# K's rotary tables kept in SBUF, four buffers for rotated rows, a split first weight load, and SyncE's reloads of Q and V rows two steps later

### Which function is being tuned?

```python
qa = _rope(qa.reshape(b, s, A_HEADS, HEAD_DIM), pos)
ka = _rope(ka.reshape(b, s, A_HEADS, HEAD_DIM), pos)
...
parts = []
for _, d in DILATED_CONFIGS:                      
    m, den, o = _band_partial(_dilate(qa[:, :, :, None], d), _dilate(ka, d), _dilate(va, d))
    parts.append((_undilate(m, b, s, d), _undilate(den, b, s, d), _undilate(o, b, s, d)))
oa = _merge(parts)
...
mix = jnp.concatenate([oa.reshape(b, s, A_W).astype(x.dtype) * jax.nn.silu(ga),
                       ob.reshape(b, s, B_W).astype(x.dtype) * jax.nn.silu(gb)], axis=-1)
out = jnp.einsum('bse,ed->bsd', mix, w_o)
return _layer_norm(ALPHA * x + out, ln_g, ln_b)
```

### What does the change do?

The eight K tables of mixer A get a buffer of their own (2 KB per partition) and come in with two DMAs at the start, tiles 0 and 1 first, tiles 2 to 7 once the first xT tile is in; mixer B keeps the two small buffers. Rotated Q tiles of mixer A go through four buffers instead of two. The first weights wA[0] come in with two DMAs: three quarters after xT tile 0, the gate columns after tile 3. For head pairs 1 and 2 (Q) and 1 to 3 (V), the wait of SyncE for the rows written to HBM and the loads back into SBUF move to two steps after the unit; the stores stay where they were.

```diff
+    ktabA = place(6144, [128, 8, 2, 4, 8], F32)
-    rot = [place(134144 + 1024 * i, [128, 512], BF16) for i in range(2)]
+    rot = [place(o, [128, 512], BF16) for o in (134144, 135168, 138240, 139264)]
...
-    rbuf = {u: n % 2 for n, u in enumerate(ROPEU)}
+    rbuf = {u: u[2] % (4 if u[0] == "RQ" else 2) for u in ROPEU}
...
@@ def dve_unit(e, u):
-            if n >= 2:
-                e.wait_ge(m_rst[n % 2].sem, m_rst[n % 2].at[u] - 16)
-                if not isb and T - 2 < 4:
-                    e.wait_ge(m_un.sem, m_un.at[("QN", 0, T - 2, 0)])
+            if isb and T >= 2:
+                e.wait_ge(m_rstb[T % 2].sem, m_rstb[T % 2].at[u] - 16)
+            elif not isb and T >= 4:
+                e.wait_ge(m_rst[T % 4].sem, m_rst[T % 4].at[u] - 16)
+                e.wait_ge(m_un.sem, m_un.at[("QN", 0, T - 4, 0)])
...
-            tab = ktab[kbuf[u]]
+            tab = ktab[kbuf[u]] if kind == "BK" else ktabA[:, T]
...
-            e.wait_ge(m.sem, m.at[u])
+            if kind == "BK":
+                e.wait_ge(m_kt[kbuf[u]].sem, m_kt[kbuf[u]].at[u])
+            elif j == 0 and T in (0, 2):
+                e.wait_ge(m_kta[T // 2].sem, 16)
...
@@ def pool_main(e):
+            if t in (0, 3):
+                cols, m = (slice(384, 512), m_wg0) if t else (slice(0, 384), m_wA[0])
+                e.dma_start(out=wA[0][:, :, cols], in_=d_wA[0].rearrange("p (k f) -> p k f", k=8)[:, :, cols]).then_inc(m.sem, 16)
             if t == 0:
-                e.dma_start(out=wA[0], in_=d_wA[0].rearrange("p (k f) -> p k f", k=8)).then_inc(m_wA[0].sem, 16)
...
@@ def sp_unit(e, u):
-            e.wait_ge(m_q3.sem, m_q3.at[(j, 4 + H)])
-            for h in range(2):
-                src = t_rot.rearrange("(x h f) t -> h x f t", x=2, h=8)[2 * j + h][:, :, hsl]
-                e.dma_start(out=QT[64 * h:64 * h + 16, hsl], in_=src).then_inc(m_rq[H].sem, 16)
+            if not j:
+                sp_q_rows(e, u)
...
         elif kind in ("K", "BK"):
-            n = KU.index(u)
-            if n + 2 < len(KU):
+            if kind == "BK" and T + 2 < 8:
                 e.wait_ge(m_ed.sem, m_ed.at[(u, 3)])
-                e.dma_start(out=ktab[kbuf[u]].rearrange("p x r f -> p (x r f)"), in_=dc["ktab"][KU[n + 2][2]]).then_inc(m_kt[kbuf[u]].sem, 16)
+                e.dma_start(out=ktab[kbuf[u]].rearrange("p x r f -> p (x r f)"), in_=dc["ktab"][T + 2]).then_inc(m_kt[kbuf[u]].sem, 16)
...
+            if not j:
+                sp_v_orders(e, u)
...
+    def sp_v_orders(e, u):
+
+        j, H = u[1], u[2] // 4
+        hsl = slice(H * 2048, (H + 1) * 2048)
+        if j:
+            e.wait_ge(m_pv.sem, m_pv.at[last_step[("A", j - 1)] if H else last_step[("A", j - 1, 4, 1)]])
+        e.wait_ge(m_vst.sem, m_vst.at[(j, H)])
+        e.dma_start(out=V16[:, 16 * H:16 * H + 16, :].rearrange("p s c -> p (s c)"), in_=t_v[hsl, :].rearrange("(m s) c -> m (s c)", s=16)).then_inc(m_v16.sem, 16)
+        e.dma_start(out=V1[:, 16 * H:16 * H + 16, :], in_=t_v[hsl, :].rearrange("(b p) c -> p b c", p=128)).then_inc(m_v1.sem, 16)
...
@@ def sp_main(e):
-        for n in range(2):
-            e.dma_start(out=ktab[n].rearrange("p x r f -> p (x r f)"), in_=dc["ktab"][KU[n][2]]).then_inc(m_kt[n].sem, 16)
+        e.dma_start(out=ktabA[:, 0:2].rearrange("p t x r f -> p t (x r f)"), in_=dc["ktab"][0:2].rearrange("t p f -> p t f")).then_inc(m_kta[0].sem, 16)
         e.wait_ge(m_xT[0].sem, 16)
+        e.dma_start(out=ktabA[:, 2:8].rearrange("p t x r f -> p t (x r f)"), in_=dc["ktab"][2:8].rearrange("t p f -> p t f")).then_inc(m_kta[1].sem, 16)
...
+            for u in units(i - 2):
+                if u[1] and u[2] % 4 == 3 and u[0] == "Q":
+                    sp_q_rows(e, u)
+                if u[1] and u[2] % 4 == 3 and u[0] == "V":
+                    sp_v_orders(e, u)
             for u in units(i):
                 sp_unit(e, u)
```

More of the change, by code:

```diff
@@ L447, in build @@
     m_sel = tally("row_orders_in", 16)
-    m_kt = [tally("k_cos_sin_in%d" % i, 16) for i in range(2)]
+    m_kt = [tally("b_k_cos_sin_in%d" % i, 16) for i in range(2)]
+    m_kta = [tally("a_k_cos_sin_in%d" % i, 16) for i in range(2)]
+    m_wg0 = tally("first_gate_w_in", 16)
     m_q3 = tally("q3_rows_out", 32)
@@ L474, in build @@
     m_mi = [tally("mix_tile_in%d" % i, 16) for i in range(2)]
-    m_rst = [tally("rope_rows_out%d" % i, 16) for i in range(2)]
+    m_rst = [tally("rope_rows_out%d" % i, 16) for i in range(4)]
+    m_rstb = [tally("b_rope_rows_out%d" % i, 16) for i in range(2)]
     m_rq = [tally("q_rope_rows_in%d" % i, 32) for i in range(2)]
@@ L596, in count_unit @@
                 m_ed.add((u, o))
-            m_rst[rbuf[u]].add(u)
+            (m_rst if kind == "RQ" else m_rstb)[rbuf[u]].add(u)
         if kind in ("K", "BK"):
@@ L600, in count_unit @@
                 m_ed.add((u, o))
-            m_kt[kbuf[u]].add(u)
+            if kind == "BK":
+                m_kt[kbuf[u]].add(u)
         if kind == "K" and T >= 4:
@@ L717, in build @@
         m_y[obuf[u]].add(u)
-    STEP0, rope_stored = {}, [[0, 0], [0, 0]]
+    STEP0, rope_stored = {}, [[0] * 4, [0] * 4]
     for st in reversed(STEPS):
@@ L807, in pe_sample_unit @@
                 once(("wA", j), m_wA[j % 2], 16 * (j // 2 + 1))
+                once("wg0", m_wg0, 16)
                 w, n = wA[j % 2], 512
@@ L897, in pe_unit @@
             once(("wA", j), m_wA[j % 2], 16 * (j // 2 + 1))
+            if kind == "G":
+                once("wg0", m_wg0, 16)
         elif kind == "RQ":
@@ L1249, in dve_unit @@
             e.wait_ge(m_ed.sem, at[(u, 1)])
-            e.tensor_tensor(out=rot[n % 2][:, :], in0=rc[:, :], in1=b[:, :], op=ALU.add).then_inc(m_ed.sem, 1)
+            e.tensor_tensor(out=rot[rbuf[u]][:, :], in0=rc[:, :], in1=b[:, :], op=ALU.add).then_inc(m_ed.sem, 1)
         elif kind == "V" and T >= 4:
@@ L1259, in dve_unit @@
         elif kind in ("K", "BK"):
-            n, m = KU.index(u), m_kt[kbuf[u]]
-            tab = ktab[kbuf[u]]
+            n = KU.index(u)
+            tab = ktab[kbuf[u]] if kind == "BK" else ktabA[:, T]
             out = (kvoK[KLONG.index(u) % 2] if kind == "K" else kvoK7) if out_k(u) else kb[kbuf[u]]
@@ L1574, in pool_piece @@
             elif g == 1:
-                for b in range(2):
+                for b in range(4):
                     e.wait_ge(m_rst[b].sem, rope_stored[1][b])
@@ L1612, in sp_unit @@
         if kind in ("RQ", "RBQ"):
-            n = ROPEU.index(u)
             e.wait_ge(m_ed.sem, m_ed.at[(u, 2)])
             dst = t_rot[:, T * 512:(T + 1) * 512] if kind == "RQ" else t_rotb[T]
-            e.dma_start(out=dst, in_=rot[n % 2][:, :]).then_inc(m_rst[n % 2].sem, 16)
+            e.dma_start(out=dst, in_=rot[rbuf[u]][:, :]).then_inc((m_rst if kind == "RQ" else m_rstb)[rbuf[u]].sem, 16)
             if kind == "RQ" and T + 3 < 8:
@@ L1695, in sp_unit, with sp_q_rows @@
             e.dma_start(out=V16[:, 0:16, :].rearrange("p s c -> p (s c)"), in_=t_v[0:2048, :].rearrange("(m s) c -> m (s c)", s=16)).then_inc(m_v16.sem, 16)
+    def sp_q_rows(e, u):
+        j, H = u[1], u[2] // 4
+        hsl = slice(H * 2048, (H + 1) * 2048)
+        e.wait_ge(m_q3.sem, m_q3.at[(j, 4 + H)])
+        for h in range(2):
+            src = t_rot.rearrange("(x h f) t -> h x f t", x=2, h=8)[2 * j + h][:, :, hsl]
+            e.dma_start(out=QT[64 * h:64 * h + 16, hsl], in_=src).then_inc(m_rq[H].sem, 16)
+    def sp_v_orders(e, u):
+        j, H = u[1], u[2] // 4
+        hsl = slice(H * 2048, (H + 1) * 2048)
+        if j:
[3 more added lines that the diff above has]
+        e.dma_start(out=V1[:, 16 * H:16 * H + 16, :], in_=t_v[hsl, :].rearrange("(b p) c -> p b c", p=128)).then_inc(m_v1.sem, 16)
     def sp_piece(e, w):
@@ L1709, in sp_piece @@
             u = ("RBQ", 0, n, 0)
-            e.wait_ge(m_rst[rbuf[u]].sem, m_rst[rbuf[u]].at[u])
+            e.wait_ge(m_rstb[rbuf[u]].sem, m_rstb[rbuf[u]].at[u])
             e.wait_ge(m_qsp.sem, m_qsp.at[n])
@@ L1735, in sp_piece @@
                 e.wait_ge(m_tq.sem, m_tq.at[n // 4])
+            if n == 0:
+                for b in range(4):
+                    e.wait_ge(m_rst[b].sem, rope_stored[1][b])
             if n >= 2:
@@ L1799, in sp_main @@
                     e.dma_start(out=cs[t].rearrange("p x f -> p (x f)"), in_=dc["CS"][t]).then_inc(m_csb[t].sem, 16)
+                    e.dma_start(out=ktab[t].rearrange("p x r f -> p (x r f)"), in_=dc["ktab"][t]).then_inc(m_kt[t].sem, 16)
             st = ended(i - 3)
```

### What does the profiler show before the change?

One profiled execution on the slowest core, in us unless ns is written; L12 is line 12 of the kernel. 1 busy time (PEld: TensorE's weight loads), 2 busy tenths in 40 slices (PEclk: granted clock), 3 DMA queues, 4 the chain that ended last, 5 costly groups with the idle time before them and its releaser, 6 DMA issues.

```text
span 991.8 us, 25236 instructions; the slowest of 8 cores (976.2 to 991.8 us)
## 1 busy us (share of the span) xinstructions
PE 822.2 (83%) x8860; PEld 478.0 (48%) x8860; DVE 625.3 (63%) x1282; ACT 610.7 (62%) x993; POOL 51.8 (5%) x80
## 2 busy tenths in 40 slices
PE   2896999669989789798798899999898887869864
PEld 1663656435646447466374464544453433424322
DVE  0232465565875777677656465567666787787686
ACT  1463568547767666576767777867766446556652
POOL 2000000102000110010000000000000000000000
PEclk9998999979999989799799999999999789979888
DMA  9998264667784786765453415617342656642443
GB/s 159 181 192 186 70 130 77 108 133 128 163 167 86 142 138 133 171 124 123 96 144 99 104 53 102 221 62 217 98 145 96 176 114 154 132 153 81 136 153 126
DMA packets 137431, 130.81 MB, mean 132 GB/s; under 512 B 61036, under 2 KB 117756, under 8 KB 135388
## 3 DMA queue, kind: packets, MB, share of 16 engines
q1 hardware_dynamic: 106396, 104.12, 37.8%
q0 software_dynamic: 30912, 25.07, 19.3%
HBM read 115.61 MB, written 37.83 MB: 155 GB/s over the span
## 4 chain that ended last, share of the span: by engine, by line
PE 52%; DMA 14%; DVE 11%; issue 11%; ACT 8%; SPq 2%; DVEq 0%; ACTq 0%; POOL 0%; POOLq 0%
PE ps L920 18%; PE ps L932 11%; PE ps L927 8%; PE scores L956 5%; PE ps L990 4%; DMA arena<-c_ktab 4%; DMA xT_sb<-xT 3%; DMA arena<-ca 3%; PE ps L1004 3%; DMA t_v<-arena 2%; ACT arena L1140 2%; DVE arena L1534 2%; SPq L1739 1%; DVE arena L1447 1%; PE ps L813 1%
## 5 line engine op out<-in xcount | busy, mean ns | idle before, releaser
L920 PE MATMUL ps<-xT_sb,arena 128*128 128x512 bf16 x1024 | 263.2, 406 | 39.3 <-DMA xT_sb<-xT 18.2
L1140 ACT ACTIVATE arena<-scores 128x1024 bf16<-128x1024 f32 (+1 forms) x236 | 237.5, 1016 | 44.1 <-PE scores L956 43.2
L1447 DVE TENSOR_TENSOR arena<-arena 128x1024 bf16<-128x1024 bf16 (+1 forms) x236 | 159.6, 682 | 69.6 <-ACT arena L1140 68.4
L920 PEld LDWEIGHTS ps<-xT_sb,arena 128*128 128x128 bf16 x1024 | 97.6, 102 | 163.6 <-issue 75.8
L932 PE MATMUL ps<-arena,xT_sb 128*128 128x128 bf16 x2560 | 159.3, 222 | 8.1 <-DMA arena<-wA 3.2
L932 PEld LDWEIGHTS ps<-arena,xT_sb 128*128 128x128 bf16 x2560 | 147.7, 99 | 18.8 <-issue 16.3
L927 PE MATMUL ps<-arena 128*128 128x512 bf16 x512 | 125.7, 398 | 29.0 <-DVE arena L1506 18.2
L990 PE MATMUL ps<-arena 128*64 128x128 bf16 (+1 forms) x1616 | 102.3, 244 | 20.1 <-DVE arena L1447 10.5
L956 PE MATMUL scores<-arena 64*128 64x128 bf16 (+1 forms) x1616 | 109.9, 253 | 8.5 <-ACT arena L1140 6.2
L1129 ACT COPY arena<-ps 128x512 f32<-128x512 f32 x64 | 37.6, 587 | 127.4 <-PE ps L920 124.8
L1004 PE MATMUL ps<-arena 128*64 128x256 bf16 (+2 forms) x904 | 96.4, 290 | 7.4 <-DVE arena L1464 2.8
(11 more groups left out here) (153 smaller groups left out, 840.4 us busy)
## 6 DMA issues: line engine op xcount, KB each, us to landing
arena<-ca SPq DMA_DIRECT2D x48, 256.0 KB, 5.6
arena<-x SPq DMA_DIRECT2D x21, 512.0 KB, 5.5
y<-arena SPq DMA_DIRECT2D x21, 512.0 KB, 3.2
arena<-c_CS SPq DMA_DIRECT2D x16, 512.0 KB, 8.4
xT_sb<-xT POOLq DMA_DIRECT2D x8, 1024.0 KB, 14.6
pkva<-arena SPq DMA_DIRECT2D x32, 256.0 KB, 4.3
arena<-t_v SPq DMA_DIRECT2D x15, 512.0 KB, 5.8
arena<-ca POOLq DMA_DIRECT2D x48, 128.0 KB, 6.2
```

Of the source, the lines that this page charges most:

```text
L920: mm = e.matmul(bank[:, :], lhsT=w[:, kc, c:c + 128], rhs=rhs, start=(kc == 0), stop=(kc == 7))
L1140: e.activation(out=pT[i % 3][:, :, lo:], in_=scores[i % 2][:, :, lo:], func=AF.Exp, scale=0.125).then_inc(m_ex.sem, 1)
L1447: e.tensor_tensor(out=p, in0=p, in1=m, op=ALU.mult).then_inc(m_mk.sem, 1)
```

### How fast was the old version?

| | before |
|---|---|
| time, median of 3 runs | 993.29 us (991.59 to 1002.72) |
| profiled execution | 993.37 us |
| its span, slowest core (core 5) | 991.8 us (all cores 976.2 to 991.8) |
| TensorE matmul busy | 822.2 us (83%) |
| VectorE, ScalarE busy | 625.3 us (63%), 610.7 us (62%) |
| granted TensorE clock, dies 0 and 1 | 0.938, 0.932 of full speed |
| chain of waits, by engine | PE 52%, DMA 14%, DVE 11%, issue 11%, ACT 8%, SyncE's queue 2% |
| TensorE's idle time that a matmul of L920 spent on xT loads | 18.2 us, 16.4 us of it in one wait |
| DMA engines busy, 0 to 95 us | 0.95 to full |

### What did the forecast say?

TensorE bounds most of the kernel but starves behind SyncE's ordered waits and DMA issues where the change acts. Terms 9 + 2 + 2 + 3 + 1 = 17 us, some 3 swallowed by later slack: 979 us, 966 to 990 for 8 in 10.

### Faster or slower?

The edit saved 1.1% of the run time.

The changed kernel takes 984.35 us (median of seven runs, lowest 981.54) against 993.29 us before; the ratio is 0.9894 with a 95% interval of 0.9853 to 0.9935, so it is some 0.65% to 1.5% faster.

What follows compares the result with a forecast made beforehand.

Steps and rivals of the forecast that it cites:

- the split 1 us: Before the second tile: a quarter of the weights less to load, perhaps 1 us against the 16.4 us wait for xT.
- The K tables in SBUF were given 3 us net: K transpose held up to 7.9 us by a late table is freed; next tile or cos/sin load may take over: 3 us.
- The xT loads keep the DMA engines full, so the start gives little: At the start, xT loads fill the DMA engines until some 95 us, so only 3 us counted for the K table.
- The way to a slower kernel that was named: Six tables delay cos/sin loads and first rotations; later V reloads meet cache loads: about 999 us; slower by over 1%: 0.04.
- 9 us between 180 and 230 us: Cache loads issued before SyncE's 9.80 us wait for V rows take back about 9 us, with part of the clock loss.
- 2 us at each of two later places: The same V-row wait ends the chain twice more, 6.12 and 5.91 us, partly filled by other work: 2 us each.
- The rotated buffers were called little: Four rotated buffers add little; no size of their own in the sum.

### Why was the prediction nearly right in the time and wrong in the reasons?

The forecast was 979 us, 966 to 990, from a sum of terms; measured are 984.35 us against 993.29. The time lies in the range and the direction is right, but the terms were not what made it. Gains below are shares of the time of the kernel before, timed beside each kernel on the same chip, and brought to its 993 us.

**The main cause of the gain is the split of the first weight load.** With the split alone the kernel before took 983.98 us, 0.9894 of its time, which is the ratio of the whole change. With the split taken out, the changed kernel took 989.44 us (0.9947); with SyncE's reloads put back instead, 988.73 us (0.9956). The intervals of these two and of the changed kernel meet, so the ratios do not rank the two parts inside the change. The mean span of the eight cores, which varies less, points to the split: it is 976.2 us for the changed kernel, 981.4 without the split and 978.7 without the moved reloads.

The prediction gave the split 1 us, as less in front of the second xT tile. That part came to 0.6 us (TensorE at the place that the kernel before reaches at 44.2 us). This is the step that failed: it priced the bytes that no longer stand ahead and not the small load that now stands between the fourth and the fifth xT tile. While that load runs, SyncE's stores and table loads land sooner: on core 5 rotated stores issued between 35 and 70 us took a median of 14.4 us instead of 28.9, and the K table that had taken 38.38 us took 17.1. TensorE's wait for the K transpose behind that table was 5.5 to 8.5 us on the eight cores and at most 2.5 us with the split, and TensorE was 10.0 us ahead at the place that the kernel before reaches at 98.9 us. VectorE still waited 7.3 to 10.3 us for a later store on six cores, without holding TensorE up by then.

**The K tables in SBUF were given 3 us net; alone they bring nothing.** With only the tables resident, and their load behind the cos/sin loads, the kernel took 993.0 us (1.0013). The wait that they end passes to the stores that free the rotated buffers, 13.4 to 20.9 us of VectorE's time on the eight cores. The prediction did say that the next load may take the wait over; that it can take all of it, and more, was not priced.

**"The xT loads keep the DMA engines full, so the start gives little" was wrong as a bound.** The DMA engines are 0.91 to fully busy up to 92 us in every one of these kernels (core 5), and yet TensorE passes the place of 98.9 us anywhere between 11.9 us sooner and 6.0 us later. Full engines leave open which of the two queues the bytes belong to, and TensorE waited for the small ones of SyncE.

**The way to a slower kernel that was named did happen, beside the gain.** The six K tables issued ahead of the second and third cos/sin loads let VectorE wait 21.8 us, and a K transpose 13.1 us, on the slowest core. Putting them behind gave 972.85 us (0.9803): the order costs the change 9 us. The prediction held this against 999 us for the whole and left it out of the sum, when the load order in the diff and the long landings of SyncE's loads already spoke for it. So the change came out near the forecast by luck: the term of the split was some 10 us too small, that of the reloads some 9 us too large, and a loss of 9 us was missing.

**SyncE's reloads: the hold-up was real, the gain a third of the forecast.** The forecast was 9 us between 180 and 230 us and 2 us at each of two later places, 13 in all; with the reloads moved alone the kernel took 989.99 us (0.9963), 3.7 us. In the changed kernel the wait behind the V store fell from 8.6 to 1.6 us on core 5. With the reloads moved alone TensorE won 4.2 us there (from 0.4 us ahead to 4.6) and 0.4 us more by 389 us. The prediction took the whole wait of TensorE's small unit, 9.1 us on core 5, as the gain. But that was the longest of eight (4.8 to 9.1 us), and 4.8 to 5.0 us of it are left on every core with the reloads moved. One cache load still takes 19.16 us of the changed kernel's chain, too. And the place is not this part's alone: with the reloads put back, the changed kernel wins 5.4 us there; with only the K tables resident it is 6.1 us, and with only the split, which changes nothing there, 3.5. That SyncE has no K table's wait between the cache loads any more may be why the tables win there; no run isolates it. How much of the 4.2 us belongs to the reloads stays open.

**The rotated buffers were called little.** Two instead of four, in the kernel with the tables behind the cos/sin loads (972.85 us, 0.9776 to 0.9829), gave 977.75 us (0.9858, 0.9803 to 0.9914); the intervals meet, so whether they give nothing or some 5 us stays open. Where stores land late, with the first weights loaded whole, they did not help the start either: with the tables behind the cos/sin loads TensorE was 4.4 us late at the place of 98.9 us with two buffers and 6.0 us with four, in kernels that differ in nothing else by then.

So the parts do not add up. Alone, split and reloads give 10.5 and 3.7 us and the tables lose 1.3 (not clear of nothing), 12.9 us in all; together, with four rotated buffers and the tables ahead of the cos/sin loads, they give 10.5, and with the tables behind 19.6.

What stays open: the traced execution of the changed kernel, the longest of five, is 4.2 us shorter than that of the kernel before in the mean of the cores, where the other four are 8 to 10 us shorter; the missing part is known only from times. Why the gate load makes room was not isolated either. Its pieces are small, it also puts off the xT tiles behind it (the fifth tile was in at 70.3 us instead of 62.1 on core 5 with the split alone), and no kernel had the one without the other. Nor was a gate load in large pieces tried, or one in another place.

### What carries over to other kernels?

When two queues fill the DMA engines, look at which queue the waits are on before calling the stretch bound by bytes: small loads and stores beside a stream of large ones often landed 25 to 44 us after their issue here, and one load of the large stream, split in two, was worth 10.5 us where the tables kept in SBUF were worth nothing. Put what is needed first at the head of the small queue: 192 KB that nobody needed yet, ahead of one table, cost about 9 us. Before pricing a wait, read it on all cores and ask what is left of it when its cause is gone. And a change of several parts needs each part alone: the part priced at 1 us carried this one, and two kernels that were level at 98.9 us had lost the same time to different waits.

### What did the runs show of the hardware?

With a load of 256 KB, read in pieces of 512 bytes, issued by GpSimd between two of 1 MB, the share of SyncE's queue was 20.9% instead of 16.5% and its packets 1560 instead of 1312 in 35 us, and its stores took half the time to land (a median of 14.4 us instead of 28.9). The Trainium skill, page "DMA: Bandwidth & Descriptors", section "Queues, rings and completion order", says that each DMA engine takes turns between the queues that have work, one whole packet at a time. The traces agree in direction, as far as the packets that the profile counts go with those of the page: where GpSimd's were 2.6 KB in the mean instead of 5.2 KB, SyncE's queue got more of the time. That the smaller packets made the room is not shown, as the split also put off the 1 MB loads behind it.

A store of 128 KB took 44.1 us to land in the kernel with the K tables alone (40.3 to 84.4 us), with the DMA engines busy throughout, and 13.7 us (38.8 to 52.5 us) in the changed kernel with the tables behind the cos/sin loads: with the same size, what else was queued made a factor of three.
